# A one-core MLA and pooling trunk step: first-head preparation, w_out's low parts and late reciprocals reordered

**Profile.** How to read it: one execution, slowest core, us unless ns; L and a number is a source line. 1 busy time by engine, 2 the same in 40 slices (tenths; PEclk the granted TensorE clock), 3 DMA queues, 4 the chain that set the end, 5 groups by cost and what they waited for, 6 DMA issues and landing times. The chain is left out here.

```text
span 1470.9 us, 23110 instructions
## 1 busy us (share of the span) xinstructions
PE 1340.0 (91%) x8141; PEld 1091.6 (74%) x8141; DVE 726.6 (49%) x1279; ACT 711.5 (48%) x1336; POOL 427.0 (29%) x416
## 2 busy tenths in 40 slices
PE   5999999999985899999999999998976799999987
PEld 1689999999973678787877777776755566666765
DVE  2632323332225776767675767675551345554443
ACT  3644454444225566666665666664553232333322
POOL 0111101110125143434342434342362332333220
PEclk9999999999997999999999999999988899999999
DMA  9631202120114000000000000002314655655520
GB/s 371 251 116 52 69 30 71 54 69 30 37 48 135 5 8 8 13 8 13 8 13 6 16 5 16 5 14 65 122 37 137 192 186 186 183 181 165 175 71 31
DMA packets 86858, 117.76 MB, mean 80 GB/s; under 512 B 17752, under 2 KB 69253, under 8 KB 84576
## 3 DMA queue, kind: packets, MB, share of 16 engines
q1 hardware_dynamic: 69976, 78.41, 17.9%
q0 software_dynamic: 3456, 25.17, 4.7%
q10 hardware_dynamic: 13328, 12.88, 2.5%
HBM read 90.70 MB, written 25.98 MB: 79 GB/s over the span
## 5 line engine op out<-in xcount | busy, mean ns | idle before, releaser
L1210 ACT ACTIVATE pt<-att_ps_s 128x512 f32<-128x512 f32 (+1 forms) x320 | 170.3, 532 | 178.1 <-PE att_ps_s L1640 97.5
L1319 POOL TENSOR_TENSOR pt_lo<-pt,pt_hi 128x512 fp32r<-128x512 f32 (+2 forms) x160 | 173.4, 1084 | 278.0 <-ACT pt_hi L1211 277.6
L1418 DVE TENSOR_REDUCE mx<-att_ps_p 128x1 f32<-128x512 f32 (+2 forms) x300 | 177.0, 605 | 99.9 <-PE att_ps_p L1610 78.5
L108 PE MATMUL front_ps_u<-h_hi,w_hi 128*128 128x256 f32 x736 | 211.4, 287 | 0.0
L109 PE MATMUL front_ps_u<-h_lo,w_hi 128*128 128x256 f32 x736 | 208.2, 283 | 0.0
L110 PE MATMUL front_ps_u<-h_hi,w_lo 128*128 128x256 f32 x736 | 206.8, 281 | 0.0
L1429 DVE TENSOR_TENSOR pt_lo<-pt,pt_hi 128x512 fp32r<-128x512 f32 (+1 forms) x160 | 130.5, 816 | 102.5 <-ACT pt_hi L1211 101.2
L1211 ACT ACTIVATE pt_hi<-att_ps_s 128x512 fp32r<-128x512 f32 (+1 forms) x320 | 169.3, 529 | 0.0
L108 PE MATMUL att_ps_o<-pt_hi,v_hi 128*128 128x512 f32 (+1 forms) x320 | 128.3, 401 | 20.8 <-DVE pt_lo L1429 10.3
L110 PEld LDWEIGHTS front_ps_u<-h_hi,w_lo 128*128 128x128 f32 x736 | 139.5, 190 | 0.0
L108 PEld LDWEIGHTS front_ps_u<-h_hi,w_hi 128*128 128x128 f32 x736 | 138.7, 188 | 0.5
(11 more groups left out here) (333 smaller groups left out, 2639.8 us busy)
## 6 DMA issues: line engine op xcount, KB each, us to landing
x_rows<-in_x_prompt_dram SPq DMA_DIRECT2D x32, 512.0 KB, 3.7
ada<-in_ada_w_dram SPq DMA_DIRECT2D x8, 1024.0 KB, 14.6
out_dram<-y ACTq DMA_DIRECT2D x16, 512.0 KB, 8.5
w_raw<-in_w_in_dram SPq DMA_DIRECT2D x8, 976.0 KB, 26.4
ada_gate<-in_ada_w_dram POOLq DMA_DIRECT2D x8, 512.0 KB, 4.1
pool_scratch<-mixed SPq DMA_DIRECT2D x32, 128.0 KB, 1.9
gate_att_scratch<-gate_a SPq DMA_DIRECT2D x16, 256.0 KB, 2.4
att_scratch<-o_cols SPq DMA_DIRECT2D x32, 128.0 KB
```

What stands on the lines that cost most here:

```text
L108: pe.matmul(out, lhs[0], rhs[0], start=first, stop=False)
L1210: act.activation(pt[:, k % 2, 0:n], ps_s[:, k % 2, 0:n], ACT.Exp, scale=SCALE)
L1319: pool.tensor_tensor(ph[1][:, k % 4, 0:n], pt[:, k % 2, 0:n], ph[0][:, k % 4, 0:n].bitcast(F32), ALU.subtract).then_inc(p_lo_ready[1], 1)
L1418: dve.tensor_reduce(mx[:, I % 2, r, c:c + 1], chunk_bank(g, n)[:, 0:width], AX.X, ALU.max).then_inc(chunk_read, 1)
```

**Timings so far.**

- median of 3 runs: 1472.69 us (1465.21 to 1473.44)
- profiled execution, its own time: 1472.64 us
- its span: 1470.9 us
- granted TensorE clock, mean: 0.969 of full

**Computes.**

```python
q_lat, ckv, kr, g_att, u, g_pool = split(rmsnorm_ada(x) @ w_in)          # prompt: 2048 rows
q  = q_lat @ w_uq          # 8 heads x (64 + 32 rotary)
k  = [ckv @ w_uk, rope(kr)]; v = ckv @ w_uv
o  = softmax(causal(q @ k.T) * SM_SCALE) @ v
mixed = concat(o * silu(g_att), pool(u) * silu(g_pool))
y  = rmsnorm(x + gate * (mixed @ w_out))
# samples: the same with a paged cache of 4096 latents for each of 8 rows
```

**Patch.** Head 0 is prepared chunk by chunk between the maxima: group I's maxima follow the preparation of chunk I + 1. The copy of the rotary keys out of PSUM goes from ScalarE to VectorE, all four subtractions of the latents' low parts go to VectorE (two were GpSimd's), and the keys' low part goes from VectorE to GpSimd. The latents and rotary keys are loaded from ScalarE's queue and the rotary table in four pieces from SyncE's. In the last head VectorE makes all eight low parts of w_out (GpSimd made four), with shorter distances between pieces, and the first gated columns are made by GpSimd in separate steps at later tiles. In the output stage the three late reciprocals, and the transfers that feed them, go from block 0 (units 2, 4, 6) to block 1 (units 18, 20, 22), and the loads of x go ahead of the tables.

```diff
     def first_work():
 
-        steps, nv = [], 0
+        steps, nv = [("prepare", 0)], 0
         for n in range(NCH):
+            I = chunks[n][0]
+            if n == 0 or chunks[n - 1][0] != I:
+                if I + 1 < NGRP:
+                    steps.append(("prepare", I + 1))
             while nv * NCH < n * NB:
                 steps.append(("values", nv))
                 nv += 1
             steps.append(("maxima", n))
-            if n + 1 < NCH and chunks[n + 1][0] != chunks[n][0]:
-                steps.append(("turn", chunks[n][0]))
+            if n + 1 < NCH and chunks[n + 1][0] != I:
+                steps.append(("turn", I))
         return steps + [("values", n) for n in range(nv, NB)]
     first = first_work()
...
-        WO_HIGH = {6 + 3 * c: c for c in range(KC)}
-        WO_LOW = {8 + 3 * c: c for c in range(KC)}
+        WO_HIGH = {6 + 2 * c: c for c in range(KC)}
+        WO_LOW = {9 + 2 * c: c for c in range(KC)}
...
             load_weights(0)
-            sp.dma_start(kr[:], kr_out).then_inc(kr_in, 16)
             for c in range(NGRP):
                 cols = slice(c * 512, (c + 1) * 512)
-                sp.dma_start(lat_t[:, :, cols], lat_cols[:, :, cols]).then_inc(lat_in[c], 16)
+                sp.dma_start(rope[:, cols], t["c_rope_cols"][:, cols]).then_inc(rope_in, 16)
                 if c == 0:
-                    sp.dma_start(rope[:], t["c_rope_cols"]).then_inc(rope_in, 16)
                     sp.dma_start(wv_raw[:], t["w_uv"].rearrange("a k h d -> (a k) (h d)")).then_inc(wv_in, 16)
             sp.wait_ge(wq_ready, 1)
             load_weights(1)
...
-                    if late(h, k) == NT + 22:
+                    if late(h, k) == NT + 30:
...
+            for c in range(NGRP):
+                cols = slice(c * 512, (c + 1) * 512)
+                act.dma_start(lat_t[:, :, cols], lat_cols[:, :, cols]).then_inc(lat_in[c], 16)
+                if c == 0:
+                    act.dma_start(kr[:], kr_out).then_inc(kr_in, 16)
             weights_high(0)
...
             act.wait_ge(filled, 1)
-            for c in range(NGRP):
-                cols = slice(c * 512, (c + 1) * 512)
-                act.wait_ge(kr_turned, c + 1)
-                act.activation(kr_cols[NOPE:QK, cols], (ps_s if c < 2 else ps_p)[0:ROPE, c % 2, :], ACT.Copy).then_inc(kr_copied, 1)
-                act.wait_ge(kr_copied, c + 1)
-                for e in range(2):
-                    last = act.activation(kk[e][0][NOPE:QK, cols], kr_cols[NOPE:QK, cols], ACT.Copy)
-                last.then_inc(kr_hi_ready, 1)
-                prepare(0, 0, c)
-            weights_high(1)
             for what, n in first:
-                if what == "values":
+                if what == "prepare":
+                    cols = slice(n * 512, (n + 1) * 512)
+                    act.wait_ge(kr_copied, n + 1)
+                    for e in range(2):
+                        last = act.activation(kk[e][0][NOPE:QK, cols], kr_cols[NOPE:QK, cols], ACT.Copy)
+                    last.then_inc(kr_hi_ready, 1)
+                    prepare(0, 0, n)
+                    if n == NGRP - 1:
+                        weights_high(1)
+                elif what == "values":
                     act.wait_ge(v_done, n + 1)
                     act.activation(v[:, n, :, 0:VD], ps_o[:, n % 2, :].rearrange("p (h d) -> p h d", h=H),
                                    ACT.Copy).then_inc(v_kept, 1)
                 elif what == "turn":
                     keep_max(0, 0, n)
-                    if n == 0:
-
-                        act.wait_ge(kr_lo_ready, 1)
-                        act.activation(kk[1][1][NOPE:QK, :], kk[0][1][NOPE:QK, :].bitcast(F32), ACT.Copy).then_inc(kr_lo_ready, 1)
+            act.wait_ge(kr_lo_ready, 1)
+            act.activation(kk[1][1][NOPE:QK, :], kk[0][1][NOPE:QK, :].bitcast(F32), ACT.Copy).then_inc(kr_lo_ready, 1)
             act.wait_ge(v_kept, NB)
             values_high(0, 0)
...
-            def low_latents(c):
-                cols = slice(c * 512, (c + 1) * 512)
-                pool.wait_ge(lat_hi_ready, c + 1)
-                pool.tensor_tensor(lat_lo[:, :, cols], lat_t[:, :, cols], lat_hi[:, :, cols].bitcast(F32),
-                                   ALU.subtract).then_inc(lat_lo_ready[1], 1)
...
-            def wo_low(c):
-                pool.wait_ge(wo_hi_ready, c + 1)
-                pool.tensor_tensor(wo[1][:, c, :], wo_raw[:, c, :], wo[0][:, c, :].bitcast(F32), ALU.subtract).then_inc(wo_lo_ready[0], 1)
-            def first_gated():
+            def first_divided():
                 pool.wait_ge(out_r_in0, 16 * LOADS)
                 pool.tensor_tensor(first_gate[:], first_gate[:], first_rec[:], ALU.mult).then_inc(gate_divided, 1)
+
+            def first_gated():
                 pool.wait_ge(gate_divided, 1)
                 pool.tensor_tensor(first_raw[:, 0:NG, :], first_raw[:, 0:NG, :], first_gate[:], ALU.mult).then_inc(out_gated, 1)
...
-                    if late(h, k) - NT in WO_LOW and WO_LOW[k] % 2 == 0:
-                        wo_low(WO_LOW[k])
...
-                    if late(h, k) == NT + 19:
+                    if late(h, k) == NT + 26:
+                        first_divided()
+                    if late(h, k) == NT + 28:
                         first_gated()
-                    if late(h, k) == NT + 25:
+                    if late(h, k) == NT + 34:
                         first_low()
-                    if late(h, k) == NT + 35:
+                    if late(h, k) == NT + 36:
                         first_gather()
...
-            low_latents(1)
             pool.wait_ge(wv_hi_ready, 1)
             pool.tensor_tensor(wv[1][:], wv_raw[:], wv[0][:].bitcast(F32), ALU.subtract).then_inc(wv_ready, 1)
-            low_latents(3)
             for c in range(NGRP):
                 q_low(0, 0, c)
             weights_low(1)
+            pool.wait_ge(kr_hi_ready, NGRP)
+            pool.wait_ge(wq_ready, 2)
+            pool.tensor_tensor(kk[0][1][NOPE:QK, :], kr_cols[NOPE:QK, :], kk[0][0][NOPE:QK, :].bitcast(F32),
+                               ALU.subtract).then_inc(kr_lo_ready, 1)
+            pool.wait_ge(kr_lo_ready, 1)
             values_low(0, 0)
...
-                    if late(h, k) - NT in WO_LOW and WO_LOW[k] % 2:
+                    if late(h, k) - NT in WO_LOW:
                         wo_low(WO_LOW[k])
-            for c in range(0, NGRP, 2):
+            def low_latents(c):
                 cols = slice(c * 512, (c + 1) * 512)
                 dve.wait_ge(lat_hi_ready, c + 1)
                 dve.tensor_tensor(lat_lo[:, :, cols], lat_t[:, :, cols], lat_hi[:, :, cols].bitcast(F32),
-                                  ALU.subtract).then_inc(lat_lo_ready[0], 1)
-            dve.wait_ge(rope_in, 16)
+                                  ALU.subtract).then_inc(lat_lo_ready, 1)
+
+            low_latents(0)
             for c in range(NGRP):
-                prepare(0, 0, c)
-
-            dve.wait_ge(kr_hi_ready, NGRP)
-            dve.tensor_tensor(kk[0][1][NOPE:QK, :], kr_cols[NOPE:QK, :], kk[0][0][NOPE:QK, :].bitcast(F32),
-                              ALU.subtract).then_inc(kr_lo_ready, 1)
+                cols = slice(c * 512, (c + 1) * 512)
+                dve.wait_ge(kr_turned, c + 1)
+                dve.tensor_copy(kr_cols[NOPE:QK, cols], (ps_s if c < 2 else ps_p)[0:ROPE, c % 2, :]).then_inc(kr_copied, 1)
+            low_latents(1)
             for what, n in first:
-                if what == "maxima":
+                if what == "prepare":
+                    dve.wait_ge(rope_in, 16 * NGRP)
+                    prepare(0, 0, n)
+                    if n + 2 < NGRP:
+                        low_latents(n + 2)
+                elif what == "maxima":
                     maxima(0, n)
...
                 if exists(g - 1, H):
                     pe.wait_ge(m_kept, NGRP * g)
+                elif c >= 2:
+                    pe.wait_ge(m_kept, c - 1)
...
-                pe.wait_ge(k_kept, NGRP * g + NGRP)
+                pe.wait_ge(k_kept, min(I + 2, NGRP) if is_first(g) else NGRP * g + NGRP)
...
-            for c in range(NGRP):
-                pe.wait_ge(lat_lo_ready[c % 2], c // 2 + 1)
-                prepare(0, 0, c)
-            pe.wait_ge(wv_ready, 1)
-            pe.wait_ge(kr_hi_ready, NGRP)
             for what, n in first:
-                if what == "values":
-
+                if what == "prepare":
+                    pe.wait_ge(lat_lo_ready, n + 1)
+                    prepare(0, 0, n)
+                elif what == "values":
+
+                    if n == 0:
+                        pe.wait_ge(wv_ready, 1)
                     if n >= 2:
                         pe.wait_ge(v_kept, n - 1)
                     cols = slice(n * P, (n + 1) * P)
                     mm3(pe, ps_o[:, n % 2, :], [lat_hi[:, QC, cols], lat_lo[:, QC, cols]], [wv[0][:], wv[1][:]],
                         True, True).then_inc(v_done, 1)
```

(37 more changed lines are left out.)

**Forecast.** The prediction took TensorE to bound the kernel, so only its idle stretches and the low clock behind them could pay. Gains of 9, 8 and 4 us summed to 21 us: 1472.7 to 1452 us, range 1441 to 1464.

**Effect.** The kernel now needs 0.84% less time.

| | before | after |
|---|---|---|
| median, 6 runs each | 1472.65 us (1465.21 to 1475.39) | 1455.57 us (1450.74 to 1459.62) |
| ratio | | 0.9916, 95% interval 0.9892 to 0.9940 |
| span of the profiled execution | 1470.9 us | 1454.3 us |

What follows compares the result with a forecast made beforehand.

Steps and rivals of the forecast that it cites:

- faster by over 1%: Whole kernel: the outcome that the change makes it over 1% faster, given a chance of 0.75.
- that with 0.21: Whole kernel: the outcome that its time stays within 1% of before, given a chance of 0.21.
- last-head term: Last head: GpSimd sheds four w_out pieces to VectorE; of TensorE's 8.7 us loss to GpSimd's splits, 4 us come back.
- output term: Output stage: block 0's 9.27 us wait leaves, 1 to 3 us return, an earlier column load helps; net gain 9 us.
- three units of 1.5 us as cover: Output block 1: transfers start after unit 17, TensorE needs VectorE's copy at unit 21; the units between hide most of them.
- Its own terms: Late sums' transfers in output block 1: 0.6 us of issue, 2 us for three more issues, 4 to 6 us of landing.
- earlier load of the second block's columns: Output stage: this 9.51 us load no longer waits for the reciprocals, worth 1 to 2 us.
- mechanism for the late sums: Output block 0: TensorE stands 9.27 us because VectorE waits for these sums ahead of a copy; their load took 6.11 us.
- Head 0's term: Start of attention: chunk 0 served earlier and maxima filling the gaps between chunks let the heads start 8 us earlier.
- VectorE's 47 us of work: Start of attention: 7 us latents, 2 key copies, 11 preparation and 26 maxima, taken to bound that stage.
- forecast's rival: Attention's start and output block 1: TensorE waits at each turn, the sums' wait returns whole; about 1476 us, slower at 0.04.

**Why the range held although the sum and each of its terms missed.**

The change took 12.4 us off 1472.65 us (ratio 0.9916, interval 0.9892 to 0.9940). The forecast was 21 us in three terms: 9 from the output stage, 8 from head 0, 4 from the last head; 1452 us, range 1441 to 1464. The direction held, and the median of 1455.57 us lies in the range. The sum did not hold: 21 us lies outside the measured 8.8 to 15.9. Of the outcomes named, "faster by over 1%" had a chance of 0.75, but the ratio says 0.8% (0.6 to 1.1) and the medians of the six runs each 1.2%, so the change lies about where the outcome with 0.75 and that with 0.21 meet. Every term was mis-sized, two far too large and one too small, and that these errors partly cancelled is luck. Alone, the three parts of the change gave 6.9 us (last head), 3.2 us (head 0) and nothing (output stage). That is about 9.4 of the 12.4 us, and the intervals leave room for the rest.

**Main cause: GpSimd's queue in the last head.** Head by head TensorE waits for the split of the exponentials into a high and a low part, half of which GpSimd makes. Before the change the gating of the first output columns (1.74 and 1.27 us) and one piece of w_out's low part (2.52 us) stood one behind the other in that queue, and TensorE stood 5.00 us behind them. The low part of those columns (2.38 us) and another piece of w_out (2.83 us) stood behind each other further on, and TensorE stood 2.29 us. The change puts the gating in two steps at later tiles, two tiles apart, and the low part later too. That alone, with new distances between w_out's pieces and with GpSimd still making half of them, made the kernel 10.4 us faster (ratio 0.9929, interval 0.9903 to 0.9954), and TensorE's waits for GpSimd's splits in the last head fell from 8.7 to 2.5 us (those for VectorE's rose from 1.7 to 2.4). Moving GpSimd's pieces of w_out to VectorE, and nothing else, gave 2.3 us with an interval that holds none (0.9960 to 1.0008). Both together gave 6.9 us (0.9933 to 0.9973). That the halves do not add up because either one breaks up the piles is a reading of the queues (with the pieces moved alone the longest wait was 2.57 us), and the intervals are too wide to prove it. The runs do not tell the new distances from the separate steps, as these were moved together. Nor do they tell idle time from clock: from 30 to 15 us before the last head's end the granted clock was 1.00 in all four traces with the new steps and 0.73 to 0.89 in the four without.

**The last-head term, 4 us, was too small, and rested on the wrong half.** It was argued from the four w_out pieces of 2.53 us that GpSimd sheds, and said of the gating only that it stays on GpSimd. The idle time before the value matmuls was the right row to read (11.2 us in all, 8.7 for GpSimd; after the change 4.5). What it hid is that 5.00 us of it was one wait. The timeline of the queue around the longest wait would have named the pile. A second effect came on top: VectorE's piece of w_out took 2.01 us on the mean before, 3.36 us at worst beside GpSimd's, and 1.21 us after the change. Taking the pieces from GpSimd was not enough for that: with them moved and the steps left where they were, VectorE's pieces took 1.20 to 2.32 us. The Trainium skill, page "SBUF — State Buffer", section "Who interferes with whom", states that a VectorE operation with both inputs in SBUF contends with GpSimd's reads, and the later one is held back until the earlier is done. The worst case agrees: GpSimd's piece ran from 1083.76 to 1086.28 us, VectorE's began at 1084.00 and ended at 1087.36, 1.08 us after GpSimd's. What these longer pieces cost TensorE no run shows.

**The output term, 9 us, did not come.** With only the late sums and reciprocals moved to block 1 and the loads of x put ahead of the tables, the kernel took 1468.38 us, ratio 1.0005 (0.9987 to 1.0024). TensorE's 9.3 us wait for VectorE's copy in block 0 went, as forecast. The step that failed is the price of what stood behind it. Two waits came up at the sample scores: 3.7 us for ScalarE, whose copy stands behind the second block's high copy and so behind a column load of 9.6 us, and 3.5 to 4.4 us for VectorE, which now waits for the late sums in block 1. The second was forecast at 1 to 3 us, with three units of 1.5 us as cover. Its own terms (0.6, 2 and 4 to 6 us, less 4.5) give 2.1 to 4.1 us. In the trace the sums landed 4.2 us after block 0's x was added, sooner than said, but TensorE had only 2.4 us of work left and not 4.5. The first wait was not forecast at all, as block 1's load looked harmless while the 9.3 us wait hid it. In all 12.8 us of waits in the stage's first 60 us became 9.3.

The forecast also expected 1 to 2 us from an earlier load of the second block's columns, and read 9.51 us for it. That row is the third block's load: the second's is issued at the stage's start in both kernels, at 1126.20 us before, and the third's only after the reciprocals, at 1153.54 us. ScalarE's copy of the third block's columns stood in front of the exponentials, and this was in before's trace a wait of 3.5 us, which other executions of the same code show at 1.0 to 2.7 us; after the change it is 0.8 us. The forecast's mechanism for the late sums is confirmed: when the changed kernel issued their load ahead of block 0's wait for x, VectorE's wait and TensorE's 3.5 us were gone. That kernel's ratio was 0.9860 (0.9828 to 0.9892), but its output stage took 340.1 us in the trace, as that of the changed kernel, so what the wait was worth is not settled.

**Head 0's term, 8 us, was too large.** With only head 0's preparation changed the kernel was 3.2 us faster (ratio 0.9978, interval 0.9955 to 1.0002, so not clear of none). VectorE's maxima ended 4.3 us earlier (501.5 against 505.9 us); then head 0's tiles waited 2.4 us for a copy of the keys' low part on ScalarE (1.9 us long), which was made early before and is now last. TensorE had idled 1.6 us there before, but the first exponential stands behind that copy too, and came only 2.5 us earlier (504.4 against 506.9 us). The forecast took VectorE's 47 us of work (its items add up to 46) for the bound and added too little idle time. VectorE was busy for 41.9 us from 440 to 502 us and waited 13.2 us for the first latents, 5.8 us for q matmuls and 2.6 us for a ScalarE copy. Nor did the first chunk start earlier: its first matmul came at 450.8 against 451.2 us, as the latents went out 2 us sooner but the weights' high copy began at 447.0 instead of 442.9 us, with both queues loading at once. The granted clock was 0.80 from 448 to 475 us after the change, as against 0.82 and 0.80 in the same stretch before.

**The forecast's rival** had the kernel slower at 1476 us, by the chunk-wise order making TensorE wait at each turn of the maxima and the sums' wait coming back whole. The turns cost what they did (5.4 us in three waits against 5.0), and of 9.3 us 3.5 came back as the sums' wait.

**What to carry to other kernels.**

When an engine has a share of the critical work, put at most one side operation between two pieces of it, and find piles by reading its queue around the consumer's longest wait, not by the sum of its waits. When a long wait of the in-order consumer is removed, ask what else lands during it: here a column load and a copy of ScalarE became the next wait, beside that for the late sums, whose load could be issued earlier. A pair of traces is one execution each: of the 4.5 us that it gave the output stage, the timed run of that part showed nothing.

**What was not expected of the hardware.**

- The same code differs by several microseconds in one stage, not only in the total: the last head took 129.7, 133.4 and 134.9 us in three traces of the same program part, with granted clocks of 0.97, 0.76 and 0.76 in the stretch from 50 to 30 us before its end. A wait of 5.00 us in one was 3.30 us in another.
- One issue of a load held SyncE's queue for 4.79 us in the kernel before, where those next to it took 0.4 to 0.9 us, so what stands behind it in the queue starts late. It is not the table that does it. In the five traces with the old order the final norm's table was held (4.4 to 4.8 us) and that of the samples' new latents took 0.60 us; in the three with the loads of x first, that of the samples' new latents was held (4.2 to 4.5 us) and the final norm's took 0.6 to 0.7 us. In all eight it was the eighth issue of the stage. Each time it was a table copied to all partitions, and no run tells whether that or its place counts.
